# Routed experts of a mixture-of-experts layer: one expert of 96 rows a step, or passes of 128 rows in column groups

**Profiler page.** How to read it: one execution, slowest core, us unless ns; L and a number is a source line. 1 busy time by engine, 2 the same in 40 slices (tenths; PEclk the granted TensorE clock), 3 DMA queues, 4 the chain that set the end, 5 groups by cost and what they waited for, 6 DMA issues and landing times. The chain is left out here.

```text
span 3414.6 us, 31747 instructions
## 1 busy us (share of the span) xinstructions
PE 3236.8 (95%) x10920; PEld 1576.8 (46%) x10920; DVE 891.6 (26%) x1638; ACT 609.6 (18%) x1328; POOL 523.5 (15%) x794
## 2 busy tenths in 40 slices
PE   8999998997899999998889999989979999999988
PEld 3555454464344444443345554544644444444433
DVE  2112663124111111111721125641241111111117
ACT  2122331101111111111121223300011111111111
POOL 1000282003110101011210002810031010101012
PEclk9999999999999999999999999999989999999999
DMA  6211423216799999997462114232067999999974
GB/s 142 74 50 62 84 62 68 86 37 216 241 349 344 350 345 351 344 346 248 181 117 74 50 62 84 62 68 91 33 217 267 339 343 348 357 337 351 343 255 164
DMA packets 245140, 677.83 MB, mean 199 GB/s; under 512 B 45920, under 2 KB 126464, under 8 KB 211968
## 3 DMA queue, kind: packets, MB, share of 16 engines
q1 hardware_dynamic: 216352, 583.63, 50.7%
q0 software_dynamic: 28672, 92.73, 10.2%
HBM read 614.46 MB, written 62.13 MB: 198 GB/s over the span
## 5 line engine op out<-in xcount | busy, mean ns | idle before, releaser
L1955 PE MATMUL expert_gu_bank<-expert_w_gu,expert_xgT 128*96 128x512 f32 x2048 | 903.2, 594 | 0.2
L1135 PE MATMUL act_bank<-xT,wring 128*128 128x512 f32 (+1 forms) x1728 | 764.2, 596 | 2.8 <-ACT work L726 1.4
L1955 PEld LDWEIGHTS expert_gu_bank<-expert_w_gu,expert_xgT 128*96 128x96 f32 x2048 | 324.4, 163 | 480.2 <-issue 480.2
L1135 PEld LDWEIGHTS act_bank<-xT,wring 128*128 128x128 f32 (+1 forms) x1728 | 319.9, 188 | 406.2 <-issue 402.2
L1975 PE MATMUL expert_y_bank<-expert_w_dn,expert_hT 128*96 128x512 f32 x1024 | 460.8, 592 | 0.8 <-ACT expert_hT L2003 0.8
L2026 DVE TENSOR_TENSOR expert_h<-expert_silu,expert_gu_bank 96x256 f32<-96x256 f32 x128 | 53.5, 418 | 864.9 <-ACT expert_silu L1995 864.9
L1975 PEld LDWEIGHTS expert_y_bank<-expert_w_dn,expert_hT 128*96 128x96 f32 x1024 | 160.6, 167 | 206.8 <-issue 205.6
L1915 POOL COPY expert_token_col<-expert_tokens 96x1 int32 (+1 forms) x128 | 23.0, 179 | 1172.5 <-PE expert_x_bank L1944 1146.1
L1995 ACT ACTIVATE expert_silu<-expert_gu_bank 96x256 f32<-96x256 f32 x128 | 48.9, 382 | 843.5 <-PE expert_gu_bank L1955 843.5
L2039 DVE COPY expert_y<-expert_y_bank 96x512 f32<-96x512 f32 x128 | 87.9, 687 | 375.0 <-PE expert_y_bank L1975 375.0
L1944 PEld LDWEIGHTS expert_x_bank<-ident,expert_xg 96*128 96x128 f32 x1024 | 134.2, 202 | 99.7 <-issue 64.0
(11 more groups left out here) (335 smaller groups left out, 2954.1 us busy)
## 6 DMA issues: line engine op xcount, KB each, us to landing
expert_w_gu<-in_exp_w_gate_dram SPq DMA_DIRECT2D x128, 1024.0 KB, 10.2
expert_w_gu<-in_exp_w_up_dram SPq DMA_DIRECT2D x128, 1024.0 KB, 15.4
expert_w_dn<-in_exp_w_down_dram SPq DMA_DIRECT2D x128, 1024.0 KB, 9.0
wring<-in_w_in_dram SPq DMA_DIRECT2D x50, 1024.0 KB, 5.4
y_scratch<-expert_y SPq DMA_DIRECT2D x128, 384.0 KB, 8.9
wring<-in_w_branch_dram SPq DMA_DIRECT2D x12, 1024.0 KB, 5.0
wring<-in_w_out_dram SPq DMA_DIRECT2D x8, 1024.0 KB, 5.1
wring<-in_w_in_dram SPq DMA_DIRECT2D x18, 256.0 KB, 10.8
```

What stands on the lines that cost most here:

```text
L1135: ins = mm(out, lhs, rhs, start=n == 0, stop=n == len(pairs) - 1)
L1955: ins = pe.matmul(bg[b][:, :].rearrange("p (a n) -> p a n", a=2), xgT[:, b, k, :], w_gu[:, j, :, k, :], start=k == 0, stop=k == 7)
```

**Old kernel.**

| | us |
|---|---|
| median of three runs (lowest, highest) | 3421.66 (3421.49, 3432.38) |
| the profiled execution: time, span | 3416.14, 3414.6 |
| TensorE matmul busy, both layers | 3236.8 (95% of the span) |
| VectorE, ScalarE, GpSimd busy | 891.6, 609.6, 523.5 |
| DMA moved | 677.83 MB, 199 GB/s in the mean |
| first layer, routing and experts to finish: the stretch of the experts | 838 to 1592 |
| first layer, finish | 1592 to 1706 |

**Computes.**

```python
def _moe(x2d, router_w, router_bias, w_gate, w_up, w_down, sh_gate, sh_up, sh_down):
    scores = jax.nn.sigmoid(jnp.dot(x2d, router_w, preferred_element_type=f32))
    _, top_idx = lax.top_k(scores + router_bias.astype(f32), TOP_K)
    top_s = jnp.take_along_axis(scores, top_idx, axis=-1)
    top_w = (top_s / top_s.sum(-1, keepdims=True) * ROUTED_SCALE).astype(x2d.dtype)
    routed = _routed_experts(x2d, top_idx, top_w, w_gate, w_up, w_down)
    shared = (jax.nn.silu(x2d @ sh_gate) * (x2d @ sh_up)) @ sh_down
    return routed + shared
...
    def expert_block(args):
        toks, wts, e = args
        xs = x2d[toks]
        h = jax.nn.silu(xs @ w_gate[e]) * (xs @ w_up[e])
        return (h @ w_down[e]) * wts[:, None]
...
        ple = jax.nn.sigmoid(x @ ple_gate_w[i]) * (p[i] @ ple_w[i])
        x = _layer_norm(DN_ALPHA * x + ffn + ple, ln2_g[i], ln2_b[i])
```

**Modification.** The 64 experts of 96 slots are cut into 48 passes of 128 rows, four experts to three passes. In a pass the stationary rows stand in equal column groups: four of 32 in two passes of three, two of 64 in the third. Each group is a matmul of its own that moves its own expert's weights. No slot of a token now names row 512, and the gather skips rows beyond 511; the gather's buffer is cleared once. The gate and up ring holds six experts, the down ring five, and the rings' space serves routing, combination and finish too. The down weights are read so that each partition's two rows lie side by side in DRAM. Both halves of the embedding's gate weights are loaded in the expert phase, and finish has 18 buffers for gathered rows in place of 12. The late rounds keep the old form.

```diff
--- before.py
+++ after.py
-EXPERT_RING = 4
+EXPERT_RING = 6
+DOWN_RING = 5
+LATE_RING = 4
...
-        "no_token": np.zeros((P, ROUNDS * SLOTS * n_exp // P), np.int32),
+        "no_token": np.full((P, ROUNDS * SLOTS * n_exp // P), seq, np.int32),
...
-    sh_gu, sh_dn = sb("sh_gu", [P, 8, 512]), sb("sh_dn", [P, 2, 1024])
+    sh_gu = keep["w_gu"][:, EXPERT_RING - 1].rearrange("p a k n -> p (a k n)").rearrange("p (k n) -> p k n", k=8)
+    sh_dn = sb("sh_dn", [P, 2, 1024])
...
-        for j in range(EXPERT_RING):
+        for j in range(DOWN_RING):
...
-            (keep["w_dn"][:, j, :, :], W["exp_w_down"][layer].rearrange("e (k p) n -> e p k n", p=P)[e])]
+            (keep["w_dn"][:, j if d is None else d, :, :], W["exp_w_down"][layer].rearrange("e (p k) n -> e p k n", p=P)[e])]
...
+PASSES = 48
+def pass_parts(p):
+    first, e = p % 3, 4 * (p // 3)
+    if first == 0:
+        return [(e, 0, 32), (e, 32, 32), (e, 64, 32), (e + 1, 96, 32)]
+    if first == 1:
+        return [(e + 1, 0, 64), (e + 2, 64, 64)]
+    return [(e + 2, 0, 32), (e + 3, 32, 32), (e + 3, 64, 32), (e + 3, 96, 32)]
+def last_pass(e):
+    return 3 * (e // 4) + (0, 1, 2, 2)[e % 4]
+def build_experts(nc, ctx, T, layer, W, keep, sem):
+    R, D = EXPERT_RING, DOWN_RING
...
+        for first, parts in enumerate((((0, 96, 0), (96, 32, 0)), ((0, 64, 32), (64, 64, 0)), ((0, 32, 64), (32, 96, 0)))):
+            for row, n, slot in parts:
+                sp.dma_start(lists[row:row + n, first, :], table[slot:slot + n]).then_inc(lists_in, 16)
+        y_rows = T["y_dram"].rearrange("e s d -> (e s) d")
+        ple_gate = W["ple_gate_w"][layer].rearrange("(p k) n -> p k n", p=P)
+        for dst, src in expert_weights(W, layer, keep, R - 1, R - 1, 0)[0:2]:
+            sp.dma_start(dst, src).then_inc(gu_in[R - 1], 16)
+        for p in range(PASSES):
+            done = [e for e in range(n_exp) if last_pass(e) == p]
+            if done:
+                sp.wait_ge(gu_full, p + 1)
+            for e in done:
+                if e + R < n_exp:
+                    for dst, src in expert_weights(W, layer, keep, e + R, e % R, 0)[0:2]:
+                        sp.dma_start(dst, src).then_inc(gu_in[e % R], 16)
+                elif e + R < n_exp + 2:
+                    half = e + R - n_exp
+                    sp.dma_start(keep["ple_gate"][half], ple_gate[:, :, 512 * half:512 * half + 512]).then_inc(ple_in, 16)
+            sp.wait_ge(y_full[1], p + 1)
+            for e in done:
+                if e + D < n_exp:
+                    dst, src = expert_weights(W, layer, keep, e + D, 0, e % D)[2]
+                    sp.dma_start(dst, src).then_inc(dn_in[e % D], 16)
+            for n in range(2):
+                sp.wait_ge(y_copied[n], p + 1)
+            sp.dma_start(y_rows[p * P:(p + 1) * P], y[:, p % 2, :]).then_inc(y_stored[p % 2], 16)
...
+        def gather(p):
+            if p >= 2:
+                pool.wait_ge(x_full[1], p - 1)
+            pool.indirect_dma_start(xg[:, p % 2, :], None, T["x1_dram"],
+                                    bass.IndirectOffsetOnAxis(token_col[:, p:p + 1], 0), bounds_check=511, oob_is_err=False).then_inc(x_in[p % 2], 16)
+
+        for p in range(PASSES):
+            if p < 3:
+                pool.wait_ge(cols_ready, (3, 5, 8)[p])
+            gather(p)
...
+        def flip_x(p):
+            b = p % 2
+            pe.wait_ge(x_in[b], 16 * (p // 2 + 1))
+            for n in range(2):
+                if p:
+                    pe.wait_ge(x_copied[n], p)
+                for k in range(4):
+                    src = xg[:, b, :].rearrange("p (m k) -> p k m", k=8)[:, 4 * n + k, :]
+                    ins = pe.transpose(bx[n][:, k * P:(k + 1) * P], src, ident[:, :])
+                ins.then_inc(x_full[n], 1)
+        def gate_up(p):
+            b = p % 2
+            for e in sorted({part[0] for part in pass_parts(p)}):
+                if (e + 1) // R:
+                    pe.wait_ge(gu_in[e % R], 32 * ((e + 1) // R))
+            if p >= 2:
+                pe.wait_ge(h_ready, p - 1)
+            for k in range(8):
+                if k % 4 == 0:
+                    pe.wait_ge(x_copied[k // 4], p + 1)
+                for e, c, n in pass_parts(p):
+                    ins = pe.matmul(bg[b][c:c + n, :].rearrange("p (a n) -> p a n", a=2), xgT[:, b, k, c:c + n], w_gu[:, e % R, :, k, :],
+                                    start=k == 0, stop=k == 7)
+            ins.then_inc(gu_full, 1)
+        def body(p):
+            b = p % 2
+            pe.wait_ge(h_ready, p + 1)
+            if p:
+                pe.wait_ge(h_copied, p)
+            for k in range(2):
+                src = h[:, b, :].rearrange("p (m k) -> p k m", k=2)[:, k, :]
+                ins = pe.transpose(bh[:, k * P:(k + 1) * P], src, ident[:, :])
+            ins.then_inc(h_full, 1)
+            if p + 1 < PASSES:
+                gate_up(p + 1)
+            if p + 2 < PASSES:
+                flip_x(p + 2)
+            pe.wait_ge(h_copied, p + 1)
+            for e in sorted({part[0] for part in pass_parts(p)}):
+                if e >= D:
+                    pe.wait_ge(dn_in[e % D], 16 * (e // D))
+            for n in range(2):
+                if p:
+                    pe.wait_ge(y_copied[n], p)
+                for k in range(2):
+                    for e, c, m in pass_parts(p):
+                        ins = pe.matmul(by[n][c:c + m, :], hT[:, k, c:c + m], w_dn[:, e % D, k, 512 * n:512 * n + 512], start=k == 0, stop=k == 1)
+                ins.then_inc(y_full[n], 1)
+        flip_x(0)
+        gate_up(0)
+        flip_x(1)
+        for p in range(PASSES):
+            body(p)
...
+        dve.memset(xg[:, :, :], 0.0).then_inc(cols_ready, 1)
+        dve.wait_ge(lists_in, 16 * 6)
+        for first, parts in enumerate((((0, 96, 0), (96, 128, 1)), ((0, 64, 1), (64, 128, 2)), ((0, 32, 2), (32, 64, 3), (64, 128, 3)))):
+            for lo, hi, e in parts:
+                dve.tensor_copy(token_col[lo:hi, first::3], lists[lo:hi, first, e::4]).then_inc(cols_ready, 1)
...
-    NB = 12
+    NB = 18
...
-    ple_w, ple_gate = sb("ple_w", [P, 2, 1024]), [keep["ple_gate_half"], sb("ple_gate_half", [P, 8, 512])]
-    p_nat, pT = sb("p_nat", [P, 4, 256]), sb("pT", [P, 2, 512])
-    gate = sb("ple_sigmoid", [P, 4, 512])
-    diag = sb("diag", [P, TOP_K, P])
-    rows, w_now = sb("rows", [P, NB, 1024]), sb("w_now", [P, 4, 8])
-    ln_g, ln_b = sb("ln_g", [P, 1024]), sb("ln_b", [P, 1024])
+    slot = [keep["w_gu"][:, n].rearrange("p a k n -> p (a k n)") for n in range(4)]
+    first, second = Region(slot[0], 4096), Region(slot[1], 4096)
+    ple_w, ln_g, ln_b, ple_gate = first.take(2, 1024), first.take(1024), first.take(1024), keep["ple_gate"]
+    p_nat, pT, gate = second.take(4, 256), second.take(2, 512), second.take(4, 512)
+    diag, w_now = sb("diag", [P, TOP_K, P]), sb("w_now", [P, 4, 8])
+    rows = [keep["w_dn"][:, n // 2, n % 2, :] for n in range(2 * DOWN_RING)] + [slot[2 + n // 4][:, 1024 * (n % 4):1024 * (n % 4) + 1024] for n in range(8)]
...
-        load(ple_gate[1][:, :, :], W["ple_gate_w"][layer].rearrange("(p k) n -> p k n", p=P)[:, :, 512:1024], ple_gate_in)
...
-                keep["ple_gate_half"] = shared.enter_context(nc.sbuf_tensor("ple_gate_half", [P, 8, 512], F32))
-                with ExitStack() as ring:
-                    keep["w_gu"] = ring.enter_context(nc.sbuf_tensor("expert_w_gu", [P, EXPERT_RING, 2, 8, 256], F32))
-                    keep["w_dn"] = ring.enter_context(nc.sbuf_tensor("expert_w_dn", [P, EXPERT_RING, 2, 1024], F32))
-                    phase(nc, build_routing, T, layer, W, keep)
-                    build_more_rounds(nc, T, layer, W, keep)
-                    phase(nc, build_experts, T, layer, W, keep, 0)
+                keep["w_gu"] = shared.enter_context(nc.sbuf_tensor("expert_w_gu", [P, EXPERT_RING, 2, 8, 256], F32))
+                keep["w_dn"] = shared.enter_context(nc.sbuf_tensor("expert_w_dn", [P, DOWN_RING, 2, 1024], F32))
+                keep["ple_gate"] = [keep["w_gu"][:, 4 + half].rearrange("p a k n -> p (a k n)").rearrange("p (k n) -> p k n", k=8) for half in range(2)]
```

More of the change, by code:

```diff
@@ L1802, in build_more_rounds @@
             with nc.If(most > r * SLOTS):
-                phase(nc, build_experts, T, layer, W, keep, r)
+                phase(nc, build_late_round, T, layer, W, keep, r)
                 phase(nc, build_combination, T, keep)
@@ L1812, in build_more_rounds, with expert_weights, build_late_round @@
     nc.all_engine_barrier()
-def expert_weights(W, layer, keep, e, j):
+def expert_weights(W, layer, keep, e, j, d=None):
     return [(keep["w_gu"][:, j, 0, :, :], W["exp_w_gate"][layer].rearrange("e (p k) n -> e p k n", p=P)[e]),
             (keep["w_gu"][:, j, 1, :, :], W["exp_w_up"][layer].rearrange("e (p k) n -> e p k n", p=P)[e]),
-            (keep["w_dn"][:, j, :, :], W["exp_w_down"][layer].rearrange("e (k p) n -> e p k n", p=P)[e])]
-def build_experts(nc, ctx, T, layer, W, keep, r, sem):
```

(133 more changed lines are left out.)

9 lines of the change are left out of this document (4 added, 5 removed).

**Forecast.** DMA was to bound the expert stage at about 675 us, 79 less; with 14 off finish that is 93 a layer, 186 in all: 3235 us, with 3130 to 3330 holding it 8 times in 10.

**Effect.** Faster: a run takes 8.5% less time than it did.

| | before | after |
|---|---|---|
| median, us | 3421.8 (3421.49 to 3432.38, 4 runs) | 3131.47 (3128.07 to 3142.91, 4 runs) |
| span of the profiled execution | 3414.6 | 3128.1 |
| DMA moved, MB | 677.83 | 662.43 |

The ratio is 0.9154, 95% interval 0.9133 to 0.9174: 290 us less.

The account below looks back on a forecast made before the run.

Parts of the forecast that it names:

- Column groups run at the same time: Expert stage: a pass's column groups overlap, 48 passes replace 64 steps; gate, up and down fall from 682 to 512 us.
- TensorE would need about 580 us a layer: Expert stage: gate, up and down at 512 us, row transposes staying near 66, so TensorE needs about 580.
- DMA then sets the pace: Expert stage: transfers fall from 701 to about 666 us and bound a stage of about 675, 79 less.
- took 41 off and put 6 on: DMA per layer: unfetched empty rows save 32 us, one more expert loaded during routing 9; embedding's second gate half adds 6.
- The price of a transfer: DMA cost used for savings: 3.76 us/MB for empty rows, 2.97 us/MB for the expert loaded during routing.
- Fewer requested rows and longer rows of down: Expert-stage DMA per layer: 2,048 empty rows not fetched save 32 us; longer down packets may give 15 back.
- Finish loses 14 us: Finish, 91.33 of 114 us busy on TensorE: without its own load of gate weights, 14 us less.
- The other side, groups taking turns: Expert stage: groups with different weights take turns, gate, up and down 1705 us a layer, kernel near 5450; slower 0.07.

**Why the prediction was right in direction and 104 us too high.**

The kernel went from 3421.8 to 3131.5 us; 3235 had been forecast, with 3130 to 3330 as the range. The measured time lies 1.5 us inside its lower end, and the lowest of four runs, 3128.1, lies outside: that the range held it owes something to luck. The direction and TensorE's part came as reasoned, the part of DMA did not.

**Column groups run at the same time: right, and the main cause.** The forecast was that four groups of 32 columns, or two of 64, cost what one full-width matmul costs. It took this from 64 records of 32 columns in the mixers that took 31 ns apiece. With the same matmuls ordered so that a group's eight steps follow each other, gate and up with four groups took 22.59 us instead of 7.07, and the kernel 4286.7 us instead of 3131.5. So the whole gain of 290 us, and more, hangs on this overlap. With it the stage is 48 passes of 12.1 us, where it was 64 steps of 11.33: 144 us a layer, nearly all of the 145 by which the stage shrank.

The Trainium skill, "TensorEngine Tiling (Array Packing)", section "Key Properties", says that tiles operate independently and that changing the tiling mode, not just the tile, drains TensorE. This trace agrees with both: four groups finish in 7.07 us what takes them 22.59 with a group's eight steps in a row, and each change between 96 and 32 columns cost about 0.15 us.

**TensorE would need about 580 us a layer: right in sum.** It is 48 x 12.1 = 581. Gate, up and down came to 516 us a layer for 512, the transposes of rows to 57 for 66; the transposes of h, about 24, stood in neither the old sum nor the new. (Neighbouring groups overlap a little, so these three add up to more than 581.)

**DMA then sets the pace, with 666 us of transfers and a stage of 675: the step that failed.** It read the DMA share of 0.93 over 754 us as 701 us of need, took 41 off and put 6 on. But the share stood near one while TensorE set the pace. The kernel before, with half of gate and up left out and every transfer kept, ran its stage in 637 us instead of 735, at 387 GB/s instead of 346: the queues had had at least 98 us to spare. The changed kernel ran at 419 GB/s, with a share of 1.02 where it had been 1.01.

The price of a transfer was not fixed either. Over the whole run the queue that carries the weights took 2.97 us of all 16 engines for each MB before (50.7% of 3414.6 us, 583.63 MB), and 2.70 after (50.4% of 3128.1 us, 583.78 MB). With the old requests put back into the changed kernel it was 2.70 too, and with the new requests alone in the kernel before 2.95. So the price fell with the new passes and not with the new requests; why it fell is open.

The new stage took 589.9 us from the first transpose of rows to finish, by TensorE's pace. Against before that is 145 less, less 12 for the later start: 133 a layer where the forecast had 79. The missing 54 a layer are 108 of gain; finish gave 4 a layer less than forecast, and the medians lie 4 further apart than the profiled executions: 108 - 8 + 4 = 104.

The Trainium skill, "DMA: Bandwidth & Descriptors", section "Where 436 GB/s comes from", gives 435 GB/s as the ceiling of the fabric, and says that between HBM and SBUF the HBM side binds, at about 358. The highest long mean here, 421 GB/s over 400 us with one core at work, stays 3% under the first and lies above the second; the measurement decides, and 346 GB/s were no limit.

**Fewer requested rows and longer rows of down are worth 32 and up to 15 us a layer: wrong by themselves, small with the rest.** No row of the trace stood behind the 15. Added to the kernel before, these two edits gave a ratio of 1.0014 (0.9995 to 1.0033), nothing. Taken out of the changed kernel they cost 23 us in both layers, as a pass then asks for 5.24 MB, 12.5 us at 418 GB/s. They keep the queues just level with TensorE. Which of the two does more was not tried, nor what the larger rings of weights are worth.

**Finish loses 14 us: about right.** It lost 10.0. TensorE's wait of 9.2 us for the second half of the gate weights is gone. What the 18 buffers in place of 12 do was not tried alone.

**The start of the stage: one cost was missed.** The first transpose of rows came 11.8 us later. Of this, 6.1 lie between the first load of the slot lists and the transpose, and 1.3 ahead of that load, after routing's last selection matmuls. Another 2.0 arose within routing, 1.7 of them in one group of 16 matmul records of the shared expert, which took 8.78 us for 7.08; the granted clock of 812 to 818 us was 0.72 instead of 1.00, so part of that time was spent at the lower of the clock's two levels. From 806 to 812 us TensorE had been busy for 4.1 of 6 us, and for 3.5 before. All five profiled kernels with the changed routing have this slow group (8.78 to 9.30 us), and none of the three with the old routing. What lowered the clock was not tried. The last 2.5 were there at routing's first matmul (786.04 and 788.57) and are not the change's: in the eight kernels, old and new alike, that matmul starts between 785.4 and 791.2.

**The other side, groups taking turns, at 5450 us** did not come. With all eight steps of a group ahead of the next group's, the kernel took 4287, as down kept its overlap and gate and up kept some.

**What to carry to other kernels.**

A busy share of the DMA engines near one, beside a TensorE that never waits, is no proof that the queues are full: look for an engine that waits for a transfer, or cut the other engine's work and see where the rate stops. To share one pass of TensorE among several weight sets, give them column groups of one width and let neighbouring matmuls fall in different groups; the order of two nested loops was worth 1155 us here. Relief of a second limit is worth nothing until the first has moved, and then it may be needed.

**What the runs showed of the hardware.**

- Matmuls that load all 128 rows and 32 columns each, with different moving data, overlap almost fully in f32: 64 records of 512 columns took 7.07 us, where in turn, at 0.43 us a record, they would take 27.4. Two groups of 64 columns did 32 records in 7.09.
- Overlap does not need strict alternation. Chains of four records a group (down, two steps) stood one after another and still took 3.68 us for 32 records. Chains of sixteen lost it but for some 1.4 to 1.6 us at each border of groups: 12.29 us for 13.7 with one border, 22.59 for 27.4 with three. That is the length of three to four records. An estimate from these lengths is that each group holds about four records in waiting; this was not tested further.
- 96 beside 32 columns do not overlap, and each change of width cost about 0.15 us, so unequal groups (16.03 us) were slower than equal ones in turn (12.29 with two groups).
- The DMA share does not grow in step with the rate: it was 0.58 at 211 GB/s and 0.83 at 309 (passes slowed on TensorE), 0.95 at 337 and 1.01 at 346 (steps of 96 rows), and 1.02 at 387, 419 and 421. Rate over share gives 364 and 372 GB/s for the first two, and 421 were reached.
- Steps of 96 rows at the limit got 387 GB/s, passes of 128 rows 418 with the same kinds of requests; why, stays open.
